# A two-layer decoder trunk on eight cores: the last two head pairs of attention interleaved by query tiles, the convolution's shift loaded before its weights

## The chip, the cores and the metric

The kernel runs on eight cores of one Trainium2 chip. Each core computes one sequence of the batch with the same program; there is no exchange between cores. The time is that of the slowest core, in microseconds (us) on the device.

A core has five engines that run their own instruction streams and meet at semaphores: TensorE (PE in the profile; its weight loads are PEld), VectorE (DVE), ScalarE (ACT), GpSimd (POOL) and SyncE (SP), which only issues transfers here. Matmuls write PSUM, eight banks of 128 x 512 floats.

## The reference, cut to what matters

```
x = short_conv_layer(x)          # layer 0
k, v = split(modulated_norm(x, kv_norm, kv_shift, kv_scale) @ w_kv)
x = stick_breaking_layer(x, k, v)  # layer 1
return rmsnorm(x, final_norm_g)

short_conv_layer:
    shift, scale, gate = split(silu(c) @ mod_w + mod_b, 3)
    h = rmsnorm(x, g) * (1 + scale) + shift
    b_gate, c_gate, u, z = split(h @ w_in, 4)
    y = b_gate * causal_dwconv(c_gate * u, conv_w) * silu(z)
    return x + gate * (y @ w_out)

stick_breaking_layer:  # q, z = split(modulated_norm(x) @ w_qz); 16 heads of 64
    for every block of 128 queries: s = q k^T / 8, causal
        log_beta = log_sigmoid(s); log_1m = log_beta - s
        a = exp(log_beta + sum of log_1m over later keys); o = a @ v
    return x + gate * ((o * silu(z)) @ w_out)
```

One sequence has 2048 positions of 1024 channels. The modulations (shift, scale and gate of three norms, 64 rows of 128 channels) come from one vector c.

## The kernel before

x lies transposed in SBUF, `xT` (128 channels by 8 chunks by 2048 positions, f32). Positions are cut into four tiles `tt` of 512.

**Modulations.** 64 chunks of 512 KB of the modulation weights are streamed by SP through staging buffers (`stage`, line 343) and reduced by VectorE against silu(c) (`reduce_mod`, line 857, busy at line 863). Four of the six buffers lie in the last quarter of `xT`, two in the last quarter of `xn`. `CHUNKS` gives the order: the eight of the convolution's scale, then the eight of its shift, then the rest. From chunk 36 on x's last quarter is loaded (`x_in(3)`), and only the two buffers in `xn` remain. `REDUCES` (line 30) says how many chunks VectorE reduces in which iteration of the convolution.

**Convolution.** 32 iterations `k`, tile `k // 8` and channel block `j = k % 8`. TensorE forms four sums of eight matmuls (line 641) in six banks in turn; ScalarE and VectorE form `y` (lines 765 to 775, 990 to 1010), GpSimd one product (line 440). The norm's shift is not added to x: TensorE multiplies it with the weights (`prep_a`, line 563, from `derb`) and VectorE copies the result as a bias (line 978); without it no sum leaves PSUM. The output sums `out_a` (line 552, bank 6) of a tile are placed by `OUTS` (line 31), their adds to x are made by VectorE (`add_a`, line 901). Eight norms are needed (`NORMS`): of x for the convolution, of its result for attention. For each, ScalarE squares x (line 729, placed by `SQUARES`), TensorE adds the squares over channels in bank 7 (`stats`, line 539), ScalarE takes Ln and Exp (`rsqrt`, lines 738 and 740), and VectorE multiplies (`normalize_a`, line 885, placed by `NORMALIZE`; `normalize_b`, line 895) or GpSimd does (line 448, `POOL_NORMALIZE`).

GpSimd issues the weights: block 0 of `wA` at the start, block 1 when x's first quarter has landed, and the rest of `wA` and `wAo` in one go when chunk 7 has landed. SP issues x's second quarter when weight block 3 has landed, and chunk 16 and later ones when block 7 has.

**Attention.** 160 units, `make_units` (line 85): head pair `jh` of eight, query tile `qt`, key block `b` from the last to the first; the units of one (`jh`, `qt`) are a chain that adds into bank 6. The loop runs over steps `s`, and in each step every engine works on units around `s`: QK of `s + 5` (line 707, and the mask at 713, in banks 0 to 3), the wide exponential of `s + 4` (line 848), two sums over keys (lines 677 and 669, banks 4 and 5), Ln and a second exponential (lines 838 and 833), products on VectorE (lines 1033 to 1055), AV of `s - 1` (line 691). Bank 7 is left for background tasks. The class `Plan` writes their order out: `first`, `early`, `second` and `main` are four places in a step, a task goes on by one of its parts in `first` and in `second`, and only one task holds the bank. Background tasks are the projections k, q, v, z of the next head pairs (lines 600 and 609), and, at the end, the output sums `out` (line 616, add at line 938) and `fin`, the final norm of a query tile (squares, stats, rsqrt, multiply at line 944), after which SP stores the tile. `end_chain` queues the output of a query tile when pair 7 has ended it. `queue_pair` queues the projections of pair `jh + 2` when pair `jh` has ended. What is left after the last step is done in turn, through bank 7.

Of the kernel before, what the change touches and what calls it, by code (L numbers as in the profile page):

```python
# [88 lines left out]

class Plan:  # L90
# [5 lines left out]
    def __init__(self, units, counts):  # L96
# [12 lines left out]
        for s in range(-5, n + 2):  # L109
# [32 lines left out]
    def queue_pair(self, jh, ready):  # L142
        if jh == 0:
            self.add(ready, Task("prep", 0, nsteps=10))
        for tt in range(NTT):
            self.add(ready, Task("k", jh, tt, nsteps=2, after=[self.task[("prep", jh, 0)]] if tt == 0 else ()))
            self.add(ready, Task("q", jh, tt, nsteps=2))
            self.add(ready, Task("v", jh, tt, nsteps=2))
            self.add(ready, Task("z", jh, tt, nsteps=6))
            if tt == 1 and 0 < jh < 7:  # L150
# [963 lines left out]
```

## Time and profile before

| | |
|---|---|
| runs | 1227.0 us median of 3 (1226.42 to 1232.95) |
| profiled execution | 1229.98 us, span 1228.4 us on the slowest core |
| the eight cores | 1212.4 to 1228.4 us, granted clock 0.943 to 0.954 |
| busy over the span | PE 81%, DVE 71%, ACT 66%, POOL 17% |
| moved by DMA | 73.13 MB |

The profile is one execution on the slowest core, core 6. Times are from the span's start. "Idle before" an instruction is followed by what ended it. The granted clock of TensorE is given as a share of 2.4 GHz; its two levels are 1.2 and 2.4. Queue q1 is SP's, q0 is GpSimd's. Shares of busy time are means over stages with different limits, so the stages are read one by one.

### The profile page before, as it was taken

The numbers are of one execution on the slowest core, as the hardware profiler recorded it, in microseconds if no ns is written. First come the engines' busy times: TensorE is split into PE (matmuls) and PEld (weight loads), VectorE is DVE, ScalarE is ACT, GpSimd is POOL, SyncE is SP. The second block draws the span as 40 slices with busy tenths as digits, with TensorE's granted clock in tenths as the row PEclk, the third lists the DMA queues.
The fourth block names the chain that finished last, engine by engine and source line by source line (L and its number), as shares of the span: only waits on it lengthen the run. The fifth ranks groups of instructions, "written<-read, shape, count | busy, mean of one in ns | idle before, by whom it ended". The sixth has DMA issues, their size and how long they took to land.

```text
span 1228.4 us, 19352 instructions; the slowest of 8 cores (1212.4 to 1228.4 us)
## 1 busy us (share of the span) xinstructions
PE 988.9 (81%) x6112; PEld 409.4 (33%) x6112; DVE 873.6 (71%) x1443; ACT 815.7 (66%) x999; POOL 214.0 (17%) x171
## 2 busy tenths in 40 slices
PE   0418988779889996887998988989989889788673
PEld 0103433324334443332433333434333333232221
DVE  0623387586764533899898898988988988978742
ACT  1113433334542534999999999999999999966621
POOL 0302111111145113220111221121112312200000
PEclk9959989979889998999999999999999999999997
DMA  8999334443303001101001010010010100101112
GB/s 206 219 199 206 113 111 131 154 149 109 138 0 69 1 1 28 26 2 35 1 2 35 2 22 15 2 35 2 1 35 2 20 16 1 18 1 69 52 68 87
DMA packets 27907, 73.13 MB, mean 60 GB/s; under 512 B 2080, under 2 KB 2080, under 8 KB 27808
## 3 DMA queue, kind: packets, MB, share of 16 engines
q1 hardware_dynamic: 20896, 50.92, 13.0%
q0 software_dynamic: 6912, 20.97, 9.8%
q8 instruction: 52, 0.85, 0.3%
q14 instruction: 47, 0.39, 0.1%
HBM read 84.47 MB, written 8.39 MB: 76 GB/s over the span
## 4 chain that ended last, share of the span: by engine, by line
PE 47%; ACT 17%; issue 14%; DVE 12%; DMA 7%; SPq 1%; another core or an unknown queue 1%; POOL 1%; ACTq 0%; DVEq 0%; POOLq 0%
PE ps L641 13%; PE ps L600 8%; DMA xT_sb<-modT 5%; ACT scratch_sb L848 5%; PE ps L552 4%; PE ps L616 4%; PE ps L677 4%; ACT scratch_sb L838 4%; PE ps L609 3%; ACT scratch_sb L833 3%; PE ps L691 3%; PE ps L707 2%; DMA xn_sb<-modT 2%; PE ps L669 2%; PE ps L713 2%
## 5 line engine op out<-in xcount | busy, mean ns | idle before, releaser
L848 ACT ACTIVATE scratch_sb<-ps 128x2048 bf16<-128x2048 f32 (+1 forms) x160 | 280.3, 1752 | 20.5 <-PE ps L713 11.8
L600 PE MATMUL ps<-xn_sb,wch_sb 128*128 128x512 bf16 x768 | 184.5, 384 | 10.9 <-DVE xn_sb L895 4.8
L641 PE MATMUL ps<-xn_sb,scratch_sb 128*128 128x512 bf16 x768 | 180.7, 386 | 2.4 <-DVE scratch_sb L990 2.4
L1049 DVE TENSOR_TENSOR scratch_sb<-scratch_sb 128x2048 bf16<-128x2048 bf16 (+1 forms) x160 | 177.8, 1111 | 1.7 <-ACT scratch_sb L833 1.7
L833 ACT ACTIVATE scratch_sb<-ps 128x1024 bf16<-128x1024 f32 (+1 forms) x160 | 158.2, 988 | 26.0 <-PE ps L677 25.6
L838 ACT ACTIVATE scratch_sb<-scratch_sb 128x1024 bf16<-128x1024 bf16 (+1 forms) x160 | 164.4, 1028 | 0.0
L1033 DVE TENSOR_SCALAR scratch_sb<-scratch_sb 128x2048 bf16<-128x2048 bf16 (+1 forms) x160 | 103.2, 645 | 69.4 <-ACT scratch_sb L848 69.4
L471 POOL TENSOR_SCALAR scratch_sb<-scratch_sb 128x512 f32<-128x512 f32 x32 | 68.1, 2129 | 379.3 <-ACT scratch_sb L799 379.3
L1037 DVE TENSOR_TENSOR scratch_sb<-scratch_sb 128x1024 bf16<-128x1024 bf16 (+1 forms) x160 | 125.8, 786 | 0.1
L677 PE MATMUL ps<-scratch_sb,cst_sb 128*128 128x512 bf16 (+1 forms) x320 | 90.1, 363 | 35.7 <-ACT scratch_sb L838 34.4
L707 PE MATMUL ps<-scratch_sb 64*128 64x512 bf16 (+1 forms) x640 | 91.4, 363 | 24.6 <-ACT scratch_sb L848 21.6
L641 PEld LDWEIGHTS ps<-xn_sb,scratch_sb 128*128 128x128 bf16 x768 | 75.8, 99 | 94.1 <-issue 9.4
L600 PEld LDWEIGHTS ps<-xn_sb,wch_sb 128*128 128x128 bf16 x768 | 69.0, 98 | 114.1 <-issue 45.9
L1055 DVE TENSOR_TENSOR scratch_sb<-scratch_sb 128x1024 bf16<-128x1024 bf16 (+1 forms) x160 | 100.9, 631 | 0.3
L641 PE MATMUL ps<-xn_sb,wch_sb 128*128 128x512 bf16 x256 | 73.9, 436 | 32.4 <-DVE xn_sb L885 31.3
L440 POOL TENSOR_TENSOR scratch_sb<-scratch_sb 128x512 f32<-128x512 f32 x32 | 48.7, 1522 | 292.5 <-ACT scratch_sb L775 292.5
L691 PE MATMUL ps<-scratch_sb 128*64 128x512 bf16 (+1 forms) x640 | 95.0, 377 | 0.0
L767 ACT ACTIVATE scratch_sb<-ps,scratch_sb 128x512 f32<-128x512 f32 x32 | 22.0, 688 | 89.2 <-PE ps L641 89.2
L765 ACT ACTIVATE scratch_sb<-ps,scratch_sb 128x512 f32<-128x512 f32 x32 | 21.8, 681 | 88.6 <-DVE scratch_sb L978 61.6
L669 PE MATMUL ps<-scratch_sb,cst_sb 128*128 128x512 bf16 (+1 forms) x256 | 71.1, 360 | 11.3 <-ACT scratch_sb L833 9.6
L863 DVE SCALAR_TENSOR_TENSOR xT_sb<-xT_sb,scratch_sb 128x1024 f32<-128x1024 f32 x24 | 29.9, 1266 | 54.0 <-DMA xT_sb<-modT 53.9
L863 DVE SCALAR_TENSOR_TENSOR xn_sb<-xn_sb,scratch_sb 128x1024 f32<-128x1024 f32 x40 | 50.3, 1273 | 25.1 <-DMA xn_sb<-modT 25.1
(95 smaller groups left out, 1315.2 us busy)
## 6 DMA issues: line engine op xcount, KB each, us to landing
xn_sb<-modT SPq DMA_DIRECT2D x40, 512.0 KB, 4.3
xT_sb<-modT SPq DMA_DIRECT2D x24, 512.0 KB, 15.0
xT_sb<-xT SPq DMA_DIRECT2D x4, 2048.0 KB, 27.0
wch_sb<-wB POOLq DMA_DIRECT2D x16, 512.0 KB, 7.0
outT<-xT_sb SPq DMA_DIRECT2D x4, 2048.0 KB, 7.4
scratch_sb<-wA POOLq DMA_DIRECT2D x12, 512.0 KB, 28.8
wch_sb<-wA POOLq DMA_DIRECT2D x4, 512.0 KB, 12.3
scratch_sb<-wAo POOLq DMA_DIRECT2D x6, 256.0 KB, 73.5
```

The lines of the kernel that those rows point to most:

```text
L600: m = e.matmul(bank(t), lhsT=wch[:, buf, kc, g * 128:(g + 1) * 128], rhs=xn[:, t.tt, kc, :], start=(kc == 0), stop=(kc == 7))
L641: i = e.matmul(ps[:, (4 * k + gi) % 6, :], lhsT=WCH(j)[:, kc, g * 128:(g + 1) * 128], rhs=xn[:, tt, kc, :], start=(kc == 0), stop=(kc == 7))
L677: i = e.matmul(ps[:, 4 + hh, c0_of(u):TT], lhsT=U, rhs=DLb[:, u % NL, hh, c0_of(u):TT], start=first(u), stop=True, skip_group_check=True)
L691: i = e.matmul(ps[hs, 6, c0_of(u):TT], lhsT=Vt[:, jh % 2, 2 * b + par, hs], rhs=Xb[:, u % NX, par, hh, c0_of(u):TT], start=first(u) and pa ...
L707: i = e.matmul(ps[:, 2 * par + hh, c0_of(u):TT], lhsT=kT[hs, jh % 2, k0:k0 + 255:2], rhs=qT[hs, jh % 2, qt * TT + c0_of(u):(qt + 1) * TT], ...
L833: e.activation(out=Pb[:, u % 2, :, c0:TT], in_=ps[:, 4:6, c0:TT], func=AF.Exp, scale=-1.0).then_inc(s_P, 1)
L838: e.activation(out=DLb[:, u % NL, :, c0:TT], in_=DLb[:, u % NL, :, c0:TT], func=AF.Ln, bias=1.0, scale=1.0).then_inc(s_L, 1)
L848: e.activation(out=Xb[:, u % NX, :, :, c0:TT].rearrange("p a b c -> p (a b) c"), in_=ps[:, 0:4, c0:TT], func=AF.Exp, scale=0.125).then_inc ...
L1033: e.tensor_scalar(out=X, in0=X, scalar1=EMAX, scalar2=None, op0=ALU.min).then_inc(s_min, 1)
L1037: e.tensor_tensor(out=DLb[:, v % NL, :, c0_of(v):TT], in0=Xv[:, 1], in1=Xv[:, 0], op=ALU.add).then_inc(s_D, 1)
L1049: e.tensor_tensor(out=Xs, in0=Xs, in1=Pb[:, s % 2, None, :, c0s:TT].to_broadcast([128, 2, 2, TT - c0s]), op=ALU.mult).then_inc(s_A, 1)
L1055: e.tensor_tensor(out=X[:, 1], in0=X[:, 1], in1=F, op=ALU.mult).then_inc(s_T, 1)
```

## The change

In attention, the chains of pairs 6 and 7 are interleaved by query tiles, and pair 7's projections are queued together with pair 6's, with earliest steps of their own. The last output weights go to a freed weight buffer instead of the k buffer, and output sums start three steps after their transfer was issued, two in a step while more than nine entries are queued. `fin` of tiles 0 to 2 is split into a task for the squares, without the bank, and one for the rest. The last tile's output is taken out of the plan: its eight sums go through banks 0 to 5 in turn, with squares and stats close behind, and the tile is stored in four pieces. `sqF` and `rstdF` move to `xn`.

In the convolution, weight block 2 is loaded alone after chunk 7, and the others after chunk 15, the last of the shift. All six staging buffers are used up to chunk 48, and x's last quarter is loaded then. Output sums come two in each of four iterations, squares four in each of two, and the norms of tiles 1 and 2 one iteration earlier; GpSimd's multiplies move from iterations 22 to 27 to 25 to 30.

```diff
-NSTG = 6
+NSTG, XSTG = 6, 48
-REDUCES = {8: 4, 9: 4, 10: 4, 11: 4, 12: 3, 13: 3, 14: 3, 15: 2, 16: 4, 17: 3, 18: 3, 19: 3, 20: 4, 21: 4}
-OUTS = {11: (0, 0, 3), 12: (0, 3, 6), 13: (0, 6, 8), 17: (1, 0, 3), 18: (1, 3, 6), 19: (1, 6, 8), 25: (2, 0, 3), 26: (2, 3, 6), 27: (2, 6, 8)}
+REDUCES = {8: 4, 9: 4, 10: 4, 11: 4, 12: 4, 13: 3, 15: 3, 16: 3, 17: 4, 18: 4, 19: 4, 20: 4, 21: 3}
+OUTS = {8 * tt + k0 + i: (tt, 2 * i, 2 * i + 2) for tt, k0 in ((0, 10), (1, 9), (2, 9)) for i in range(4)}
-SQUARES = {1: 3, 2: 11, 3: 15, 4: 18, 5: 21, 6: 28}
-NORMALIZE = {7: 1, 15: 2, 22: 3}
-POOL_NORMALIZE = {22: (4, 0, 3), 23: (4, 3, 6), 24: (4, 6, 8), 25: (5, 0, 3), 26: (5, 3, 6), 27: (5, 6, 8)}
+SQUARES = {1: 3, 2: 11, 3: 19, 4: 22, 5: 25, 6: 29}
+NORMALIZE = {6: 1, 14: 2, 22: 3}
+POOL_NORMALIZE = {25: (4, 0, 3), 26: (4, 3, 6), 27: (4, 6, 8), 28: (5, 0, 3), 29: (5, 3, 6), 30: (5, 6, 8)}
 def squares_in(k):
-    return [(no, c) for no, k0 in SQUARES.items() for c in {0: (0, 1), 1: (2, 3, 4), 2: (5, 6, 7)}.get(k - k0, ())]
+    return [(no, c) for no, k0 in SQUARES.items() for c in {0: (0, 1, 2, 3), 1: (4, 5, 6, 7)}.get(k - k0, ())]
+WO_STEPS, OUTS_EARLY = 3, 9
 def make_units():
-    return [(jh, qt, b) for jh in range(8) for qt in range(4) for b in range(2 * qt + 1, -1, -1)]
+    chains = [(jh, qt) for jh in range(6) for qt in range(4)]
+    chains += [(6, 0), (6, 1), (7, 0), (7, 1), (6, 2), (7, 2), (6, 3), (7, 3)]
+    return [(jh, qt, b) for jh, qt in chains for b in range(2 * qt + 1, -1, -1)]
...
-            if self.outs and self.outs[0][0] <= s:
+            outs_on = s >= self.wo_at + WO_STEPS
+            if outs_on and len(self.outs) > OUTS_EARLY:
                 self.start(self.outs, s, self.early[s])
             self.advance(self.second[s])
             if self.queue and self.queue[0][0] <= s:
                 self.start(self.queue, s, self.main[s])
-            else:
+                if ("wo", 7, 0) in self.task and self.task[("wo", 7, 0)].done:
+                    self.wo_at = min(self.wo_at, s)
+            elif outs_on:
                 self.start(self.outs, s, self.main[s])
...
+        if jh == 7:
+            order[:8] = [("k", 0), ("q", 0), ("z", 0), ("k", 1), ("q", 1), ("v", 0), ("z", 1), ("v", 1)]
+        for i, (kind, tt) in enumerate(order):
+            if jh == 7:
+                ready = 116 if kind != "v" else 122
...
-        if jh == 7:
+        if jh == 7 and qt < 3:
             outs = [Task("out", jh, qt, jo, nsteps=2) for jo in range(8)]
-            self.outs += [[s + 1, t] for t in outs]
-            self.outs.append([s + 1, Task("fin", jh, qt, nsteps=8, free_at=4, after=outs)])
+            squares = Task("sq", jh, qt, nsteps=3, bank=False, after=outs)
+            self.outs += [[s + 1, t] for t in outs + [squares, Task("fin", jh, qt, nsteps=5, after=[squares])]]
...
-        if qt == 3 and jh + 2 < 8:
+        if qt == 3 and jh + 2 < 7:
             self.queue_pair(jh + 2, s)
+            if jh == 4:
+                self.queue_pair(7, s)
...
             w.wait_ge(s_m[buf_of(7)], 16 * nth_of[7])
-            for j in range(2, 8):
+            load(wA_d, 2, WCH(2), s_w[2])
+            w.wait_ge(s_m[buf_of(15)], 16 * nth_of[15])
+            for j in range(3, 8):
                 load(wA_d, j, WCH(j), s_w[j])
...
-                elif i == 36:
-                    w.wait_ge(s_red, 36)
+                elif i == XSTG:
+                    w.wait_ge(s_red, XSTG)
                     x_in(3)
...
-            w.wait_ge(s_res, 16 * NTT)
+            for c in range(0, 8, 2):
+                w.wait_ge(s_fx, 24 + c + 2)
+                e.dma_start(out=out_d[:, c:c + 2, tl(3)], in_=xT[:, c:c + 2, tl(3)]).then_inc(s_res, 16)
+            w.wait_ge(s_res, 16 * 7)
...
+            for jo in range(8):
+                if jo >= 6:
+                    w.wait_ge(s_xb, 24 + jo - 5)
+                out_b(ps[:, jo % 6, :], 3, jo)
+                if jo >= 2:
+                    stats(11, [jo - 2], sqF)
+            stats(11, [6, 7], sqF)
...
                 for no, k0 in SQUARES.items():
-                    if k == k0 + 4:
+                    if k == k0 + 3:
                         rsqrt(no, rstd[:, no % 2, :])
```

## Rows read from the trace of the kernel before

**Rows 1.** Three stages: stretch, its us, busy us of PE, PEld, DVE, ACT, POOL; granted clock

```profile
155.80:424.80 269.00, 235.20 (x1082) 102.63 (x1081) 176.16 (x272) 105.22 (x205) 62.40 (x45) 0.92 0.31 98
1051.70:1185.40 133.70, 103.67 (x520) 36.18 (x518) 100.96 (x156) 93.24 (x102) 5.02 (x4) 0.97 0.11 36
1185.40:1228.40 43.00, 18.89 (x72) 6.45 (x72) 16.69 (x24) 5.49 (x10) 0.00 (x0) 0.79 0.26 98
```

**Rows 2.** Timeline of TensorE, start: start, us, instructions, idle before

```profile
87.21 0.99 PE L563 MATMUL ps<-derb_sb,wch_sb 128*128 128x1 bf16 x32 [25.41 <-DVE derb_sb L877]
...
107.37 7.07 PE L641 MATMUL ps<-xn_sb,scratch_sb 128*128 128x512 bf16 x32
114.27 0.94 PE L563 MATMUL ps<-derb_sb,scratch_sb 128*128 128x1 bf16 x32
...
123.05 0.59 PE L539 MATMUL ps<-scratch_sb,cst_sb 128*128 128x512 bf16 x1 [6.09 <-ACT scratch_sb L729]
...
159.74 1.91 PE L641 MATMUL ps<-xn_sb,wch_sb 128*128 128x512 bf16 x3 [3.11 <-DVE xn_sb L885]
```

**Rows 3.** Timelines of GpSimd and VectorE: weights issued; last chunk of the shift

```profile
48.52 6.34 POOL L425 DMA_DIRECT2D scratch_sb<-wA  x12 [17.05 <-DMA xT_sb<-modT]
...
85.28 1.23 DVE L863 SCALAR_TENSOR_TENSOR xT_sb<-xT_sb,scratch_sb 128x1024 f32<-128x1024 f32 x1 [6.00 <-DMA xT_sb<-modT]
```

**Rows 4.** DMA from 70 to 86 us: queues, MB, share; x's second quarter

```profile
q0 software_dynamic: 579, 2.11, 74.8%
q1 hardware_dynamic: 578, 1.14, 28.3%
...
xT_sb<-xT SPq DMA_DIRECT2D x1, 2048.0 KB, 51.8
```

**Rows 5.** Timeline of VectorE, iterations 9 and 10: four reductions

```profile
175.57 0.74 DVE L990 SCALAR_TENSOR_TENSOR scratch_sb<-ps,scratch_sb 128x512 f32<-128x512 f32 x1
176.23 1.21 DVE L863 SCALAR_TENSOR_TENSOR xT_sb<-xT_sb,scratch_sb 128x1024 f32<-128x1024 f32 x1
177.37 0.08 DVE L863 DVE_READ_ACCUMULATOR xT_sb<-xT_sb,scratch_sb 128x1 f32 x1
...
183.95 0.75 DVE L990 SCALAR_TENSOR_TENSOR scratch_sb<-ps,scratch_sb 128x512 f32<-128x512 f32 x1
```

**Rows 6.** Timelines of SP, VectorE and TensorE around x's last quarter

```profile
220.73 0.56 SPq L501 DMA_DIRECT2D xT_sb<-xT  x1
...
235.50 1.23 DVE L863 SCALAR_TENSOR_TENSOR xn_sb<-xn_sb,scratch_sb 128x1024 f32<-128x1024 f32 x1 [11.20 <-DMA xn_sb<-modT]
...
248.80 1.91 PE L641 MATMUL ps<-xn_sb,wch_sb 128*128 128x512 bf16 x3 [7.55 <-DVE xn_sb L885]
```

**Rows 7.** Timelines of VectorE, GpSimd and TensorE, iterations 21 to 23

```profile
335.00 5.12 DVE L885 SCALAR_TENSOR_TENSOR xn_sb<-xT_sb,der_sb,scratch_sb 128x512 bf16<-128x512 f32 x3
...
336.17 5.07 POOL L448 TENSOR_TENSOR xn_sb<-xT_sb,scratch_sb 128x512 bf16<-128x512 f32 x3
...
348.22 0.58 PE L539 MATMUL ps<-scratch_sb,cst_sb 128*128 128x512 bf16 x1 [4.58 <-ACT scratch_sb L729]
```

**Rows 8.** Timeline of ScalarE: second exponentials of four steps

```profile
1048.06 1.10 ACT L833 ACTIVATE scratch_sb<-ps 128x1024 bf16<-128x1024 f32 x1
...
1051.67 1.12 ACT L833 ACTIVATE scratch_sb<-ps 128x1024 bf16<-128x1024 f32 x1
...
1080.96 1.02 ACT L833 ACTIVATE scratch_sb<-ps 128x1024 bf16<-128x1024 f32 x1 [0.71 <-PE ps L677]
...
1087.17 1.02 ACT L833 ACTIVATE scratch_sb<-ps 128x1024 bf16<-128x1024 f32 x1 [1.61 <-PE ps L677]
```

**Rows 9.** Tail: timelines of ScalarE and VectorE; loads by median us to landing

```profile
1208.49 4.26 ACT L729 ACTIVATE wch_sb<-xT_sb 128x512 bf16<-128x512 f32 x8 [23.24 <-DVE xT_sb L938]
...
1215.07 5.39 DVE L944 SCALAR_TENSOR_TENSOR xT_sb<-xT_sb,vecs_sb,wch_sb 128x512 f32<-128x512 f32 x8 [6.68 <-ACT wch_sb L740]
...
xn_sb<-modT SPq DMA_DIRECT2D x40, 512.0 KB, 4.3
```

More of the change, by code:

```diff
@@ L144, in queue_pair @@
             self.add(ready, Task("prep", 0, nsteps=10))
[L145 to L150, printed above, removed]
+        order = [(kind, tt) for tt in range(NTT) for kind in "kqvz"]
+        if jh == 7:
[3 more added lines that the diff above has]
+                ready = 116 if kind != "v" else 122
+            self.add(ready, Task(kind, jh, tt, nsteps=6 if kind == "z" else 2, after=[self.task[("prep", jh, 0)]] if i == 0 else ()))
+            if i == 7 and 0 < jh < 7:
                 self.add(ready, Task("prep", jh + 1, nsteps=10))
@@ L523, in sync @@
             for s in range(-5, n + 2):
-                for t, i in plan.first[s] + plan.second[s] + plan.main[s]:
-                    if t.kind == "fin" and i == 7:
+                for t, i in plan.first[s] + plan.early[s] + plan.second[s] + plan.main[s]:
+                    if t.kind == "fin" and i == 4:
                         w.wait_ge(s_fx, t.at["fx"])
                         e.dma_start(out=out_d[:, :, tl(t.tt)], in_=xT[:, :, tl(t.tt)]).then_inc(s_res, 16)
-            w.wait_ge(s_res, 16 * NTT)
+            for c in range(0, 8, 2):
+                w.wait_ge(s_fx, 24 + c + 2)
+                e.dma_start(out=out_d[:, c:c + 2, tl(3)], in_=xT[:, c:c + 2, tl(3)]).then_inc(s_res, 16)
+            w.wait_ge(s_res, 16 * 7)
         def tensor(e):
@@ L553, in out_a, with out_b @@
                 i.then_inc(s_oA, 1)
+            def out_b(dst, tt, jo):
+                for j in range(8):
+                    i = e.matmul(dst, lhsT=WOB(j)[:, jo * 128:(jo + 1) * 128], rhs=gate(j, tt), start=(j == 0), stop=(j == 7))
+                i.then_inc(s_out, 1)
             def prep_a(j):
@@ L613, in part @@
                         w.wait_ge(s_wob, 128)
-                        w.wait_ge(s_oz, 4 * 7 + t.tt + 1)
-                        for j in range(8):
-                            m = e.matmul(bank(t), lhsT=WOB(j)[:, t.jo * 128:(t.jo + 1) * 128], rhs=gate(j, t.tt),
-                                         start=(j == 0), stop=(j == 7))
-                        m.then_inc(s_out, 1)
-                    elif t.kind == "fin" and i in (1, 2, 3):
-                        stats(8 + t.tt, {1: (0, 1, 2), 2: (3, 4, 5), 3: (6, 7)}[i], sqF)
+                        w.wait_ge(s_oz, t.chain)
+                        out_b(bank(t), t.tt, t.jo)
+                    elif t.kind == "fin" and i == 0:
+                        stats(8 + t.tt, range(8), sqF)
                     elif t.kind == "sum" and i == 0:
@@ L851, in scalar @@
                 part(plan.main[s])
+            for c in range(8):
+                w.wait_ge(s_xb, 24 + c + 1)
+                squares(11, [c], sqF)
+            w.wait_ge(s_fx, 16)
+            rsqrt(11, rstdF[:, 1, :])
         def vector(e):
@@ L1061, in vector @@
                     e.tensor_tensor(out=gate(jh, qt), in0=ps[:, 6, :], in1=gate(jh, qt), op=ALU.mult).then_inc(s_oz, 1)
+            for jo in range(8):
+                w.wait_ge(s_out, 24 + jo + 1)
+                add_b(ps[:, jo % 6, :], 3, jo)
+            w.wait_ge(s_rst, 12)
+            finish_norm(3, range(8))
         with nc.Block() as block:
```

80 lines of the change are left out of this document (39 added, 41 removed).

## The prediction

> **What bounds the kernel now.** I read the table of stages first [rows 1]. The convolution's iterations 8 to 31 take 269 us, with TensorE busy for 235 of them at a mean granted clock of 0.92; the last 24 steps of attention take 133.7 us and no engine is busy for more than 104 of them; then come 43 us in which nothing is left but the last query tile's output. So none of the three stages the change touches runs at the speed of its busiest engine: what is to be seen in each is a wait.
>
> The timeline of TensorE [rows 2] shows the start. Iteration 0's sums are done by 62, and the engine then idles 25.4 us for `derb`, the convolution's shift. After iterations 1 to 3 it idles 6.1 us more for squares of x's second quarter, and resumes at 123.05. VectorE's row [rows 3] says why the shift is late: its last chunk is reduced at 85.28, straight after a wait for the transfer. The queues between 70 and 86 [rows 4] show the reason: weights (q0) and the sync queue (q1) pass the same number of packets, but weights take 75% of the engines' time. The second quarter of x, queued behind the shift, needs 51.8 us to land.
>
> From iteration 8 VectorE sets the pace. One iteration with four reductions takes 183.95 - 175.57 = 8.4 us [rows 5], a reduction 177.37 - 176.23 = 1.14 of it, so 8.4 - 4.6 = 3.8 us is its fixed part. TensorE needs 6.9 us for 32 matmuls (107.37 to the next block at 114.27, [rows 2]), so 1.73 for eight and 0.22 for one. Where x's last quarter is loaded, only two of six staging buffers remain: issued at 220.73, it holds the next chunk back until 235.50 [rows 6], and TensorE pays later, 7.55 us before a norm that is due that very moment. Around 335 to 348 [rows 7] three normalizing multiplies take 5.12 us beside GpSimd's own, and TensorE waits 4.58 us for squares that are late behind them.
>
> In attention ScalarE sets the pace: a step without an output sum takes 3.6 us, one with two takes 6.2 [rows 8]. The reason is the single bank 7: a sum of eight matmuls must be added by VectorE before the next may start.
>
> **Start (iterations 0 to 7).** GpSimd issued all weights from block 2 on at 48.5 [rows 3]; now it issues block 2 alone then and holds blocks 3 to 7 and the output weights until chunk 15 has landed. Rates from [rows 4]: q1 alone would move 1.14 MB / (0.283 x 16 us) = 252 GB/s, q0 2.11 / (0.748 x 16) = 176. Chunks 12 to 15 (2.1 MB) are 8.3 us, block 2 (1.05 MB) 6 us, so 62.8; chunks 14 and 15 are issued only as earlier ones are reduced, so I take 67, from 63 to 72. The shift is ready at 69 instead of 87. But what is late next? Blocks 3 to 7 start 18 us later. Block 3 alone takes 6 us and some 3 to start: 76. That also releases x's second quarter, which now has no chunk ahead of it; before, it landed at about 122 (squares and a handover before 123.05), 37 us after the last chunk at 85, so now at 113 (105 by the packet rate of [rows 4], 122 if the total of bytes decides). Blocks 4 to 7 follow every 8 us (1.05 MB at 132 GB/s), 84 to 108, before TensorE wants them. It reaches iteration 4 at about 97, idles for the squares until 114, and gains **9 us** on 123.05 (0 to 17).
>
> **Iterations 8 to 31.** I add up, for each, the larger of TensorE (6.9, 1.73 for an output sum, 0.22 for a stat) and VectorE (3.8, 1.14 for a reduction, 0.7 for an add, 5.4 for eight normalizing multiplies, the price of eight of that form in [rows 9]). With two sums in each of four iterations instead of 3, 3, 2: 8 and 9, 16.8 us; 10 to 13, 43.4; 14 (norm) to 16, 23.7; 17 to 20, 42.5; 21, 7.8; 22 to 24, 22.5; 25 to 28, 43.4; 29 to 31, 25. The sum is 225 us; the same sum over the schedule before is 234, so 35 of its 269 us were stalls. Which go? The norms of tiles 1 and 2 are finished an iteration before TensorE needs them (their longest waits are 3.11 us of [rows 2] and 7.55 of [rows 6]); GpSimd's multiplies move from iterations 22 to 24, where VectorE's norm stands, to 25 to 30; and the rsqrt is no longer wanted in the iteration that starts the next stats (4.58 us of [rows 7], and the slow matmuls after it).
>
> Which stays? Six buffers until chunk 48 move the stall, they don't remove it. x's last quarter is issued when 48 reductions are done, in iteration 17, and chunk 48, whose reduction is the next thing VectorE does, is queued behind it. By [rows 6] that is 14.8 us in which neither `y` nor an add is made. TensorE has six blocks of 1.73 us before it needs the add of iteration 18, as long as VectorE needs in any case, so nearly all 14.8 us lie on the path, with some 2 for slow matmuls afterwards; then two buffers again, 3 us over iterations 18 to 21. 225 + 15 + 2 + 3 = 245, so **24 us** (10 to 36; the upper end if half the stall is hidden).
>
> **Attention.** Pairs 0 to 5 keep their order. Pair 7's sixteen projections move forward to steps 117 to 132, one per step, as now; they stay under ScalarE. The output weights of blocks 6 and 7 are issued at step 133; the sums start at 136 instead of 143, three steps or 11 us later, and a transfer of 512 KB needs 4.3 [rows 9]. The planner's rule gives two sums in steps 136 to 139, 144, 145 and 148, one in ten others, and all of tiles 0 to 2 finished by 158. Priced singly: 24 steps of 3.6 are 86, less 5 for three of half width and 7 for the last four, which lack the wide exponential, half a step's work: 74; seven times 6.2 - 3.6 for two sums, 18; ten times 0.6 for one (half of what one of two costs, less the part that ScalarE covers: an estimate), 6; 24 squares at 4.3 / 8, 13, three rsqrt of some 1.3, 4, and 24 final multiplies at 5.4 / 8, 16 [rows 9]. That is 131 us against 133.7, if nothing overlaps. The other end is the busiest engine: VectorE's 101 us and the 5.4 of eight multiplies that move in from the tail, 106. I take 124, nearer to the sum, because the sum before was as far above its engines: **10 us** (0 to 25).
>
> **Tail.** Before, ScalarE idles 23.2 us while eight sums and adds go through the one bank; squares, stats, rsqrt, multiplies and the store follow in turn [rows 9]. After: 64 matmuls and six stats without a pause, 70 x 0.22, 15.3; the last add and square with their handovers, 1.5; from the last square to the first multiply 2.3 (1212.75 to 1215.07); multiplies, 5.5; the last store of 512 KB, 4.3 by the row of loads of that size. 28.9 against 43, so **14 us** (12 to 16). The store is cut into four pieces of 512 KB. The 2 MB store took 7.9 us from the last multiply to the end, so the cut gains 3.6 if a piece costs what a load does. The Trainium skill ("DMA: Bandwidth & Descriptors", Bandwidth) speaks against it: transfers should be batched to 1 MiB or more; from its fit, 2.0 us and the bytes at 436 GB/s, a piece is an estimated 3.2 us and the uncut store 6.8, so even by the page the last piece ends 3.6 us sooner, because the first three run under the multiplies.
>
> **Sum.** 9 + 24 + 10 + 14 = 57. The profiled execution took 1230.0 us (span 1228.4); the runs' median is 1227.0. 1230 - 57 = 1173; I say 1172.
>
> **Rivals.**
> (a) The start is bound by bytes: nothing won there, and the full 14.8 us stall with its slow matmuls as above plus another 5. 9 + 5 less: 1187. For it: the two queues together fill the DMA engines (74.8 + 28.3%, [rows 4]), so what weights lose, x may not win.
> (b) The one bank still decides in attention, nothing overlaps: 131 to 134, 1180 to 1183. For it: the sum before held to the same rule.
> (c) More overlap: half the stall is hidden (7) and attention takes 112 (12): 1154. For it: all three engines have a quarter of that stage free.
> (d) GpSimd's multiplies still collide, in iterations 25 to 30: 3 us each as in [rows 7], 18 in all, 1190. Against: VectorE has 5 us free in each there. The Trainium skill ("SBUF — State Buffer", Who interferes with whom) says that a VectorE instruction with two SBUF inputs is blocked for as long as a GpSimd instruction that reads SBUF holds the shared port; [rows 7] agree: 5.12 us where three of eight in 5.39 [rows 9] are 2.0.
> (e) The other side. If in steps 136 to 159 each waits as the dearest do (sum, add, squares and multiplies all in turn through bank 7 and the in-order queues), the gains elsewhere, 47 us, are used up when the stage takes 133.7 + 47 = 181 us, 7.5 per step; above 7.8 the kernel is slower. Against: 6.2 us for steps with two sums, and only seven of those.
>
> **Chances.** Forecast 0.5 (1162 to 1184), (a) 0.13, (b) 0.1, (c) 0.17, (d) 0.06, (e) 0.04. The range must reach (c) and (a): 1150 to 1194. About 0.5%, 6 us, is what a measurement of this kernel can tell from no change: faster 0.96, same 0.02, slower 0.02.
>
> **What would show it.** `derb` at 66 to 72 and TensorE resuming at 105 to 118; no wait of matmuls for a norm at the start of iterations 8 and 16; a wait of 10 us or more in iteration 18, behind x's last quarter; iteration 31 ending near 391; last sums starting near 1142, and 29 us from there to the end. I am wrong if x's second quarter lands as late as now, if iteration 17's stall doesn't reach TensorE, or if steps 136 to 159 take more than 135 us.

## The result, and where the time went

The changed kernel takes 1199.8 us (median of five) against 1229.4 us for the kernel before beside it; the ratio is 0.973, with a 95% interval of 0.9692 to 0.9768. In one of the five executions, and in one each of e2, e3, e10 and e11 below, a die ran at a granted clock of 0.81 to 0.89; these are left out of the ratios, and the other four here lie between 1191.3 and 1204.3. The forecast was 1172, in a range of 1150 to 1194. The changed kernel once more (e9, below) took 1192.8, ratio 0.9706 (0.9681 to 0.973). The profiled execution took 1191.5 us, span 1189.9. So the change wins 38.5 us of span where 57 were forecast. Between the medians of the eight cores of the two profiled executions, 1222.2 and 1185.5, it wins 36.7.

The table of stages of the changed kernel answers to [rows 1]; the stretches begin and end at the same instructions.

```profile
154.40:404.40 250.00, 226.73 (x1085) 101.97 (x1084) 177.72 (x268) 105.66 (x206) 60.44 (x45) 0.95 0.37 106
1033.80:1160.20 126.40, 99.49 (x498) 34.17 (x498) 105.36 (x161) 93.57 (x98) 0.00 (x0) 0.96 0.11 41
1160.20:1189.90 29.70, 18.04 (x72) 7.54 (x72) 11.40 (x16) 6.27 (x10) 0.00 (x0) 0.79 0.30 112
```

| part | forecast | before | after | gain |
|---|---|---|---|---|
| start to iteration 8's first matmul | 9 | 155.8 | 154.4 | 1.4 |
| iterations 8 to 31 | 24 | 269.0 | 250.0 | 19.0 |
| from there to step 136 | 0 | 626.9 | 629.4 | -2.5 |
| steps 136 to 159 | 10 | 133.7 | 126.4 | 7.3 |
| tail | 14 | 43.0 | 29.7 | 13.3 |
| span | 57 | 1228.4 | 1189.9 | 38.5 |

**Start.** GpSimd, SP and TensorE in the changed kernel, against [rows 2, 3]:

```profile
66.20 5.28 POOL L438 DMA_DIRECT2D scratch_sb<-wA  x10 [17.51 <-DMA xT_sb<-modT]
...
76.43 0.54 SPq L513 DMA_DIRECT2D xT_sb<-xT  x1
117.71 1.00 SPq L534 DMA_DIRECT2D xn_sb<-modT  x2
...
67.69 0.99 PE L583 MATMUL ps<-derb_sb,wch_sb 128*128 128x1 bf16 x32 [5.43 <-DVE derb_sb L907]
...
121.77 0.58 PE L554 MATMUL ps<-scratch_sb,cst_sb 128*128 128x512 bf16 x1 [23.91 <-ACT scratch_sb L758]
```

The shift came as forecast: `derb` holds TensorE up for 5.43 us instead of 25.41. But the idle time has only moved. SP issues x's second quarter at 76.43, nothing stands ahead of it, and its squares are done so late that TensorE idles 23.91 us and resumes at 121.77, against 123.05 before. Even that 1.3 us is the luck of the core: the profile before shows the core that was latest there. Over the eight cores x's second quarter landed at 111 to 122 before (median 117) and lands at 117 to 121 now (median 120), and `y` of iteration 7, VectorE's last instruction there, has moved from 155.5 to 159.0 in the median. The queues in the stretch in which that transfer is under way, against [rows 4]:

```profile
q0 software_dynamic: 1978, 5.64, 73.3%
q1 hardware_dynamic: 1067, 2.21, 26.8%
```

The transfer has 26.8% of the engines' time (x is nearly all of q1's 2.21 MB), and weights, issued 18 us later than before, keep the rest until the end of it.

**Iterations 8 to 31.** The matmuls' waits for norms at the start of iterations 8 and 16 (3.11 us in [rows 2], 7.55 in [rows 6]) are gone. The wait behind x's last quarter is where it was expected (SP, VectorE, TensorE; compare [rows 6]):

```profile
252.94 0.55 SPq L513 DMA_DIRECT2D xT_sb<-xT  x1
...
270.00 1.23 DVE L893 SCALAR_TENSOR_TENSOR xn_sb<-xn_sb,scratch_sb 128x1024 f32<-128x1024 f32 x1 [17.14 <-DMA xn_sb<-modT]
...
273.31 1.01 PE L567 MATMUL ps<-scratch_sb,wo_sb 128*128 128x512 bf16 x2 [14.48 <-DVE xT_sb L931]
```

**Tail.** Eight sums without a wait for the bank, multiplies, and four stores (TensorE, VectorE; then two rows of the page's list of issues: the three whole tiles and the four pieces, KB each and us to landing). Compare [rows 9], where the multiplies began at 1215.07, 29.7 us after the first sum at 1185.40 [rows 1]; here they begin 20.9 us after it:

```profile
1160.26 1.01 PE L572 MATMUL ps<-scratch_sb,wo_sb 128*128 128x512 bf16 x2 [1.23 <-DVE scratch_sb L1097]
...
1181.18 5.39 DVE L980 SCALAR_TENSOR_TENSOR xT_sb<-xT_sb,vecs_sb,xn_sb 128x512 f32<-128x512 f32 x8 [2.83 <-ACT xn_sb L769]
...
outT<-xT_sb SPq DMA_DIRECT2D x3, 2048.0 KB, 7.3
...
outT<-xT_sb SPq DMA_DIRECT2D x4, 512.0 KB, 3.0
```

### The profile page after: what moved, and what is told of

It is laid out like the page before. It is cut to its first block, busy times and chain, and to the rows that moved or that the text cites. A ratio compares the mean times of both kernels' runs of the same rounds, so it can differ in the third digit from the quotient of the medians.

```text
span 1189.9 us, 19339 instructions; the slowest of 8 cores (1179.5 to 1189.9 us)
## 1 busy us (share of the span) xinstructions
PE 980.5 (82%) x6112; PEld 410.5 (34%) x6112; DVE 879.2 (74%) x1443; ACT 816.1 (69%) x999; POOL 211.6 (18%) x171
## 3 DMA queue, kind: packets, MB, share of 16 engines
q1 hardware_dynamic: 21968, 50.92, 14.3%
q0 software_dynamic: 6912, 20.97, 10.3%
HBM read 84.47 MB, written 8.39 MB: 78 GB/s over the span
## 4 chain that ended last, share of the span: by engine, by line
PE 44%; ACT 16%; issue 14%; DVE 13%; DMA 10%; SPq 1%; POOL 1%; DVEq 0%; ACTq 0%; POOLq 0%
PE ps L620 9%; PE ps L658 8%; ACT scratch_sb L872 5%; PE ps L567 4%; PE ps L572 4%; PE ps L694 4%; DMA xT_sb<-xT 4%; PE ps L629 4%; DMA xT_sb<-modT 4%; ACT scratch_sb L862 3%; ACT scratch_sb L857 3%; PE ps L708 3%; PE ps L724 3%; DMA xn_sb<-modT 2%; PE ps L730 2%
## 5 line engine op out<-in xcount | busy, mean ns | idle before, releaser
L620 PE MATMUL ps<-xn_sb,wch_sb 128*128 128x512 bf16 x768 | 186.2, 386 | 10.9 <-DVE xn_sb L925 4.8
L658 PE MATMUL ps<-xn_sb,scratch_sb 128*128 128x512 bf16 x768 | 178.1, 383 | 0.0
L724 PE MATMUL ps<-scratch_sb 64*128 64x512 bf16 (+1 forms) x640 | 92.5, 367 | 19.3 <-ACT scratch_sb L872 16.2
L658 PE MATMUL ps<-xn_sb,wch_sb 128*128 128x512 bf16 x256 | 66.4, 414 | 16.5 <-DVE xn_sb L915 15.9
L758 ACT ACTIVATE scratch_sb<-xT_sb 128x512 bf16<-128x512 f32 x64 | 35.5, 620 | 64.7 <-DMA xT_sb<-xT 46.0
L796 ACT ACTIVATE scratch_sb<-ps,scratch_sb 128x512 f32<-128x512 f32 x32 | 22.0, 687 | 74.9 <-PE ps L658 74.8
L554 PE MATMUL ps<-scratch_sb,cst_sb 128*128 128x512 bf16 x64 | 26.1, 416 | 56.5 <-ACT scratch_sb L758 56.4
L1080 DVE TENSOR_SCALAR scratch_sb<-scratch_sb 128x1024 bf16<-128x1024 bf16 (+1 forms) x160 | 69.0, 431 | 0.1
```

The lines of the kernel that those rows point to most:

```text
L620: m = e.matmul(bank(t), lhsT=wch[:, buf, kc, g * 128:(g + 1) * 128], rhs=xn[:, t.tt, kc, :], start=(kc == 0), stop=(kc == 7))
L658: i = e.matmul(ps[:, (4 * k + gi) % 6, :], lhsT=WCH(j)[:, kc, g * 128:(g + 1) * 128], rhs=xn[:, tt, kc, :], start=(kc == 0), stop=(kc == 7))
L724: i = e.matmul(ps[:, 2 * par + hh, c0_of(u):TT], lhsT=kT[hs, jh % 2, k0:k0 + 255:2], rhs=qT[hs, jh % 2, qt * TT + c0_of(u):(qt + 1) * TT], ...
```

## Experiments

Eight kernels undo or vary one thing in the changed kernel, e9 repeats it, and e8, e11 and e12 join edits. Times are medians, or the profiled execution where that is said. The kernel before took 1233.6 us beside e1 to e4, 1230.2 beside e5 to e8, 1228.0 beside e9 to e11 and 1234.7 beside e12. Stretches are read from the profiled execution.

### The start: e1, e2, e12

e1 issues x's second quarter right behind the shift's last chunk:

```diff
                 if i == 16:
-                    w.wait_ge(s_w[3], 32)
                     x_in(1)
                     w.wait_ge(s_w[7], 32)
```

> The changed kernel, with x's second quarter issued right behind the shift's last chunk, not after weight block 3 has landed. Theory (the two queues share the engines unevenly: while GpSimd's queue holds weights, the sync queue gets about 65 GB/s, so a transfer that must be early has to move before the weights are there): it is issued at about 60, uses the gap from 62 to 67 in which the DMA engines idle, lands at 80 to 90 instead of 121; TensorE no longer idles the 24 us at 98; weights land later, block 7 at 115 to 125, just as iteration 7 wants it; iteration 8 starts at 132 to 140 instead of 154, and the time is 15 to 22 us below the changed kernel's 1191.5. Rival (only the bytes count): what x wins the weights lose; TensorE waits for blocks 3, 4 and on instead, iteration 8 starts at 150 or later, and the gain is under 5 us.

Measured: 1167.1 us, ratio 0.9467 (0.9425 to 0.951). The timelines of e1 (SP, ScalarE, TensorE):

```profile
60.32 0.80 SPq L513 DMA_DIRECT2D xT_sb<-xT  x1
115.03 0.86 SPq L533 DMA_DIRECT2D xn_sb<-modT  x2
...
99.42 2.18 ACT L757 ACTIVATE scratch_sb<-xT_sb 128x512 bf16<-128x512 f32 x4
...
71.04 0.99 PE L582 MATMUL ps<-derb_sb,wch_sb 128*128 128x1 bf16 x32 [5.70 <-DVE derb_sb L906]
...
131.06 9.23 PE L657 MATMUL ps<-xn_sb,wch_sb 128*128 128x512 bf16 x42
```

The transfer is issued at 60.32 and landed 23.3 us later. The squares follow iteration 3 with no wait for it, TensorE goes from 73 to 155 without a wait, and iteration 8 starts at 131.06, 23.3 us earlier: a little more than the theory had, and the rival, under 5, is out. Weight block 7 is no later for it: chunk 16, which waits for that block, is issued at 115.03 (117.71 without the edit). The queues of e1 from 62 to 72 show how:

```profile
q1 hardware_dynamic: 1480, 2.93, 90.0%
q0 software_dynamic: 56, 0.16, 10.3%
```

SP's queue moves 2.93 MB in 10 us, six times the rate it had beside the weights, and much of it while GpSimd still waits for the shift before it issues more weights, when the changed kernel's DMA engines run dry (nothing moves from 65.6 to 67.2).

e2 puts the weights' order of before back into the changed kernel (blocks 2 to 7 in one go after chunk 7):

```diff
-            load(wA_d, 2, WCH(2), s_w[2])
-            w.wait_ge(s_m[buf_of(15)], 16 * nth_of[15])
-            for j in range(3, 8):
+            for j in range(2, 8):
```

> The changed kernel with the weights' order of before alone put back (blocks 2 to 7 in one go after chunk 7). Theory: the new order is worth next to nothing, since TensorE resumes for x's second quarter at the same time either way: derb back at 85 to 88, TensorE's second idle stretch shrinks from 24 us to about 6, it resumes at 121 to 125, and the time is within 4 us of the changed kernel. Rival: the new order did win the 9 us forecast, and something else in the start ate them: 7 to 10 us slower than the changed kernel.

Measured: 1193.2 us, ratio 0.9659 (0.9607 to 0.9712). TensorE of e2:

```profile
87.48 0.99 PE L580 MATMUL ps<-derb_sb,wch_sb 128*128 128x1 bf16 x32 [23.83 <-DVE derb_sb L904]
...
123.00 0.58 PE L551 MATMUL ps<-scratch_sb,cst_sb 128*128 128x512 bf16 x1 [5.97 <-ACT scratch_sb L755]
```

The wait for `derb` is back, the wait for x's squares shrinks by as much, and TensorE resumes at 123.00. So the new order of weights is worth about 1 us by itself, or nothing: the theory holds.

e12 has the edit of e1 and that of e2 together:

> The first edit (x's second quarter right behind the shift's last chunk) together with the weights' order of before (blocks 2 to 7 in one go after chunk 7). Theory (x is early only if the weights are held back too: while they are in flight the sync queue moves 65 to 71 GB/s, and four chunks of the shift stand ahead of x in it): derb at 85 to 88, x's second quarter at 105 to 120; TensorE waits for derb and hardly for x, iteration 8 starts at 146 to 152 instead of 131, and the time is 1182 to 1190. Rival (the place of x in its queue decides alone): iteration 8 starts at 136 or earlier, 1163 to 1172, as with the first edit.

Measured: 1193.2 us, ratio 0.9654 (0.9601 to 0.9706). TensorE of e12, and its queues from 60 to 82:

```profile
87.86 0.99 PE L579 MATMUL ps<-derb_sb,wch_sb 128*128 128x1 bf16 x32 [25.68 <-DVE derb_sb L903]
...
124.48 0.58 PE L550 MATMUL ps<-scratch_sb,cst_sb 128*128 128x512 bf16 x1 [6.72 <-ACT scratch_sb L754]
```

```profile
q0 software_dynamic: 792, 2.87, 76.7%
q1 hardware_dynamic: 794, 1.53, 25.6%
```

Both were off: issued at 58.20, x's second quarter still lands at 123, and iteration 8 starts at 157.0, later than the theory's 146 to 152. With the weights in flight the two queues pass equal numbers of packets, but weights take three times the engines' time, and the four chunks of the shift stand ahead of x. So iteration 8 starts at 155.7 with neither edit (e2), 154.4 with the weights held back, 157.0 with x first, and 131.1 with both. Neither edit gains anything without the other.

### x's last quarter: e3, e4

e3 has it issued by GpSimd in iteration 17, on its own queue:

```diff
-                    x_in(3)
...
+                if k == 17:
+                    w.wait_ge(s_red, XSTG)
+                    e.dma_start(out=xT[:, :, tl(3)], in_=xT_d[:, :, tl(3)]).then_inc(s_x[3], 16)
```

> The changed kernel with x's last quarter issued by GpSimd in iteration 17, on its own queue, so that chunks 48 and on are not queued behind its 2 MB. Theory (the stall of iteration 18 is one of order in a queue): chunk 48 lands 4 to 8 us after its issue instead of 17, TensorE's 14.5 us wait shrinks below 6, gain 8 to 12 us. Rival (the stall is one of bytes, or GpSimd's queue takes the larger share as it does with weights): chunk 48 still lands 12 us or more after its issue, the wait stays above 10, gain under 4.

Measured: 1192.1 us, ratio 0.9658 (0.9617 to 0.9698). The issue by GpSimd, VectorE and TensorE of e3, and three rows of issues: the two chunks that SP issues from 256.35 on, the next two, issued from 261.50 on, and x's transfer:

```profile
258.50 0.98 POOL L467 DMA_DIRECT2D xT_sb<-xT  x1
...
260.19 1.23 DVE L895 SCALAR_TENSOR_TENSOR xn_sb<-xn_sb,scratch_sb 128x1024 f32<-128x1024 f32 x1 [3.92 <-DMA xn_sb<-modT]
...
275.69 1.23 DVE L895 SCALAR_TENSOR_TENSOR xn_sb<-xn_sb,scratch_sb 128x1024 f32<-128x1024 f32 x1 [11.20 <-DMA xn_sb<-modT]
...
278.39 1.01 PE L569 MATMUL ps<-scratch_sb,wo_sb 128*128 128x512 bf16 x2 [7.83 <-DVE xT_sb L933]
...
xn_sb<-modT SPq DMA_DIRECT2D x2, 512.0 KB, 4.4
...
xn_sb<-modT SPq DMA_DIRECT2D x2, 512.0 KB, 13.4
...
xT_sb<-xT POOLq DMA_DIRECT2D x1, 2048.0 KB, 18.0
```

Half of each theory. Chunk 48 comes at once (VectorE waits 3.92 us for it, not 17.14). But this does not show that the second queue let it pass: GpSimd, busy with a product until then, issues x at 258.50, 2 us after SP has issued chunks 48 and 49. The next two chunks, issued while x's 2 MB are under way (18.0), take 13.4 us instead of 4.4, though they are on another queue; VectorE waits 11.20 us for the first of them, and TensorE still loses 7.83. From `y` of iteration 7 to `y` of 31 it takes 243.4 us, against 246.3 and 249.5 in the two profiles of the changed kernel; but between the cores of one of those executions this stretch differs by 6 and 10 us. The medians of the eight cores are 242.8 against 244.0 and 244.8, so the edit wins 1 to 2 us, as the rival had it. What waits is what is issued while the 2 MB are under way, on either queue; the order of issue decided which chunk that was.

e4 cuts it into four pieces on SP's queue:

```diff
+X3AT = [49, 51, 53, 55]
...
-                    x_in(3)
...
+                if i in X3AT:
+                    c = 2 * X3AT.index(i)
+                    e.dma_start(out=xT[:, c:c + 2, tl(3)], in_=xT_d[:, c:c + 2, tl(3)]).then_inc(s_x[3], 16)
```

> The changed kernel with x's last quarter cut into four pieces of 512 KB, on the sync queue behind chunks 49, 51, 53 and 55. Theory: each piece delays two chunks by 2 to 3 us, which VectorE's other work in the iteration (6 of 10.6 us) covers; the 14.5 us wait becomes waits of 0 to 2 us, gain 9 to 14 us. Rival: with two buffers left every transfer is on the path, four pieces cost 3 us each and more in iterations 18 to 21, and x's squares in iteration 19 wait for the last piece; gain under 5.

Measured: 1185.1 us, ratio 0.9619 (0.9579 to 0.9659). TensorE's waits in e4:

```profile
263.24 0.59 PE L570 MATMUL ps<-scratch_sb,wo_sb 128*128 128x512 bf16 x2 [1.18 <-DVE xT_sb L934]
...
275.35 0.59 PE L570 MATMUL ps<-scratch_sb,wo_sb 128*128 128x512 bf16 x2 [1.59 <-DVE xT_sb L934]
...
284.41 0.58 PE L557 MATMUL ps<-scratch_sb,cst_sb 128*128 128x512 bf16 x1 [3.72 <-ACT scratch_sb L761]
```

One wait of 14.48 has become three of 6.5 us together, the last of them for squares of the last piece. The same stretch takes 236.1 us here and 236.7 in the median of the eight cores: 7 to 8 less than the changed kernel's medians. The theory is right in kind, but the last wait, 3.72, is longer than its "0 to 2 us", and the gain falls short of its 9 to 14.

### The convolution's lists: e10, beside e9

e9 is the changed kernel again.

> The changed kernel once more, unaltered, to have it in the same rounds as the other two: 1190 to 1200 us. x's second quarter lands at 118 to 126, TensorE's wait for it ends at 121 to 127, iteration 18's wait is 11 to 16 us.

It took 1192.8 us; its profiled execution 1194.1, with waits of 23.76 us for x's second quarter and 16.03 in iteration 18. e10 has the lists of before (`REDUCES`, `OUTS`, `SQUARES`, `NORMALIZE`, `POOL_NORMALIZE` and the cut of `squares_in` are the removed lines of the diff), and with them:

```diff
-NSTG, XSTG = 6, 48
+NSTG, XSTG = 6, 36
...
-                    if k == k0 + 3:
+                    if k == k0 + 4:
...
-                if k == 9:
+                if k == 10:
                     add_bias(2, 3)
```

> The changed kernel with the convolution's lists of before (reductions, output sums, squares, norms, GpSimd's multiplies, x's last quarter at chunk 36, rsqrt four iterations after the first square); the start's weights, attention and tail stay changed. Theory (the lists are worth what VectorE's own boundaries show, 263.4 - 246.3, and the 24 us of the forecast came of setting a sum over VectorE's iterations against TensorE's 269): from y of iteration 7 to y of iteration 31 VectorE takes 260 to 267 us again, the whole is 15 to 20 us slower than the changed kernel. Rival (the lists are worth the 24, and something else in the change costs 5): 22 to 27 us slower.

Its profiled execution took 1211.2 us. VectorE's last instruction of iterations 7 and 31 in e10:

```profile
160.63 0.68 DVE L1046 TENSOR_TENSOR scratch_sb<-scratch_sb 128x512 bf16<-128x512 f32 x1
...
427.24 0.69 DVE L1046 TENSOR_TENSOR scratch_sb<-scratch_sb 128x512 bf16<-128x512 f32 x1 [1.23 <-POOL scratch_sb L456]
```

That is 266.6 us, against 249.5 in e9: the lists are worth 17.1, by the medians of the eight cores too (261.9 and 244.8), and the whole is 17 us slower, as the theory had it. The same two instructions in the kernel before and in the changed kernel, 263.4 and 246.3 us apart (263.3 and 244.0 in the median of the cores):

```profile
162.83 0.68 DVE L1010 TENSOR_TENSOR scratch_sb<-scratch_sb 128x512 bf16<-128x512 f32 x1
...
426.21 0.69 DVE L1010 TENSOR_TENSOR scratch_sb<-scratch_sb 128x512 bf16<-128x512 f32 x1 [1.23 <-POOL scratch_sb L440]
```

```profile
160.00 0.69 DVE L1046 TENSOR_TENSOR scratch_sb<-scratch_sb 128x512 bf16<-128x512 f32 x1 [0.17 <-DVE scratch_sb L1039]
...
406.27 0.69 DVE L1046 TENSOR_TENSOR scratch_sb<-scratch_sb 128x512 bf16<-128x512 f32 x1 [0.17 <-DVE scratch_sb L1039]
```

### Attention and tail: e5, e6, e7, e11

e5 has the chains in turn again:

```diff
-    chains = [(jh, qt) for jh in range(6) for qt in range(4)]
-    chains += [(6, 0), (6, 1), (7, 0), (7, 1), (6, 2), (7, 2), (6, 3), (7, 3)]
+    chains = [(jh, qt) for jh in range(8) for qt in range(4)]
```

> The changed kernel with the chains of pairs 6 and 7 in turn again (everything else of the change kept, the tail through six banks too). The output sums of tile 0 can then start at step 143 instead of 136 and two of tile 2, its squares, stats and multiplies are left after the last step. Theory (the interleaving's gain is that the output of tiles 0 to 2 lies under more steps): the stretch from step 136 to the last tile's sums grows from 126.4 us to between 132 and 138, the tail stays at 28 to 31. Rival (the gain of the attention stage comes from the pieces of the norm placed otherwise, and the order of chains adds nothing): 124 to 129.

Measured: 1198.6 us, ratio 0.9752 (0.9719 to 0.9786). TensorE and VectorE of e5:

```profile
1161.22 1.06 PE L571 MATMUL ps<-scratch_sb,wo_sb 128*128 128x512 bf16 x2
...
1163.01 5.39 DVE L979 SCALAR_TENSOR_TENSOR xT_sb<-xT_sb,vecs_sb,xn_sb 128x512 f32<-128x512 f32 x8 [6.67 <-ACT xn_sb L768]
```

Step 136's exponential is at 1029.68, so the stretch to the last tile's first sum at 1161.22 is 131.5 us, and the tail 34.1: tile 2's eight multiplies at 1163.01 stand in VectorE's queue ahead of the adds. Together 165.6 against 156.1: on this core the interleaving is worth 9.5 us, 5.1 of it in the stretch. By the medians of the eight cores (162.8 and 156.5) it is worth 6, and the ranges do not meet (161.4 to 165.6, 156.1 to 158.3). The theory had the stretch at 132 to 138 and the tail unchanged: its reason holds, but the stretch grew less, and part of the price is paid in the tail.

e6 has at most one output sum in a step:

```diff
-WO_STEPS, OUTS_EARLY = 3, 9
+WO_STEPS, OUTS_EARLY = 3, 99
```

> The changed kernel with never more than one output sum in a step (the second place of a step is not used). Three sums of tile 2 and its whole norm are then left after the last step. Theory (a second sum in a step costs 2 us or so, less than the 2.9 us of a sum after the last step): steps 136 to 159 get 10 to 15 us shorter, what is left after them takes 20 to 25 us, so the stretch to the last tile's sums grows from 126.4 to between 131 and 140. Rival (the single bank decides, and a second sum costs a step as much as a sum alone or more): 122 to 128.

Measured: 1200.3 us, ratio 0.9766 (0.973 to 0.9803); by its profiled execution, what it loses to the changed kernel lies ahead of step 136. Its first and last exponential of the stretch (ScalarE), and the last tile's first sum (TensorE):

```profile
1040.64 1.09 ACT L857 ACTIVATE scratch_sb<-ps 128x1024 bf16<-128x1024 f32 x1
...
1143.14 1.02 ACT L857 ACTIVATE scratch_sb<-ps 128x1024 bf16<-128x1024 f32 x1 [6.12 <-PE ps L694]
...
1165.57 0.75 PE L572 MATMUL ps<-scratch_sb,wo_sb 128*128 128x512 bf16 x2
```

From first to last exponential it takes 102.5 us, against 118.95 in the changed kernel (1033.79 to 1152.74): 16.4 less. What is left costs 22.4 instead of 7.5, and the tail 1.4 more. The rival's range holds: 156.1 us both ways. In a step with two sums TensorE is nearly full: 2 x 1.73 us for them and 2.1 for QK, the sums over keys and AV, in the 6.2 of [rows 8]. But the bank is not out of it: in the changed kernel's stretch TensorE's largest group of waits is that of output sums for VectorE's add, 8.3 us in 12 waits. No run gave the sums a second bank, so which of the two sets the price stays open.

e7 stores the last tile in one transfer:

```diff
-            for c in range(0, 8, 2):
-                w.wait_ge(s_fx, 24 + c + 2)
-                e.dma_start(out=out_d[:, c:c + 2, tl(3)], in_=xT[:, c:c + 2, tl(3)]).then_inc(s_res, 16)
-            w.wait_ge(s_res, 16 * 7)
+            w.wait_ge(s_fx, 32)
+            e.dma_start(out=out_d[:, :, tl(3)], in_=xT[:, :, tl(3)]).then_inc(s_res, 16)
+            w.wait_ge(s_res, 16 * 4)
```

> The changed kernel with the last tile stored in one transfer of 2 MB behind the last multiply instead of four of 512 KB. Forecast: the end comes 7 to 8 us after the last multiply instead of 3.3, so the stretch from the last tile's first sum to the end grows from 29.7 to between 33 and 35. Rival (four small transfers cost as much as one large one): 29 to 31.

Measured: 1208.4 us, ratio 0.9832 (0.9792 to 0.9872). TensorE and VectorE of e7, and the row of its store:

```profile
1170.75 1.01 PE L571 MATMUL ps<-scratch_sb,wo_sb 128*128 128x512 bf16 x2 [1.22 <-DVE scratch_sb L1096]
...
1191.67 5.39 DVE L979 SCALAR_TENSOR_TENSOR xT_sb<-xT_sb,vecs_sb,xn_sb 128x512 f32<-128x512 f32 x8 [2.83 <-ACT xn_sb L768]
...
outT<-xT_sb SPq DMA_DIRECT2D x1, 2048.0 KB, 7.2
```

The span ends at 1204.6, 33.9 us after the first sum: 4.2 more, as forecast. (The rest of e7's time lies ahead of the tail.)

e11 is e8 (below) with QK ahead of the background task in each step:

```diff
-                part(plan.main[s])
                 u = s + 5
...
                     i.then_inc(s_qk, 1)
+                part(plan.main[s])
```

> The kernel with both helpful edits, and in each step of attention TensorE makes QK of the unit five steps ahead before the background task, not after it. Theory (in steps with sums ScalarE waits for QK, 13.7 us in 12 waits of steps 136 to 159, because QK stands behind a sum that itself waits for bank 7): these waits go, the stretch from step 136 to the last tile's sums shrinks from 128.2 to between 116 and 124 us, the time is 1147 to 1155. Rival (TensorE is full in these steps, 5.5 us of matmuls in 6.2, and what QK no longer waits for the sums over keys wait for): 126 to 130, time unchanged.

Measured: 1293.2 us, ratio 1.0488 (1.0436 to 1.0541). Both missed the main thing. Steps 136 to 159 with what follows take 131.1 us, near the rival's range; but steps 0 to 135 take 671.4 us instead of e8's 553.3. Waits of QK for the wide exponential (us in total, times, longest us) in those steps, first in e11, then in e8:

```profile
PE ps L725 <- ACT scratch_sb L874: 149.4, 102, 3.5
```

```profile
PE ps L726 <- ACT scratch_sb L874: 14.5, 19, 1.8
```

QK can't start until ScalarE has emptied its banks. The task had filled that time; behind QK it comes after the wait, and pushes the next step's sums back. The old order lets ScalarE wait 13.7 us in 24 steps, and saves 118 in the 136 before them.

### Both edits that helped: e8

e8 joins the edits of e1 and e4.

> Both of the two edits that helped: x's second quarter right behind the shift's last chunk, and x's last quarter in four pieces behind chunks 49 to 55. Theory (two stalls in different places that TensorE pays in full): the gains add, 23 us at the start and 10 at iteration 18, and the time is 1150 to 1160. Rival (what is won early is waited for later, as the modulations' chunks, which begin only when weight block 7 has landed, set VectorE's pace in iterations 8 to 21): 1162 to 1168, no better than the first edit alone.

Measured: 1158.6 us, beside 1230.2 for the kernel before; ratio 0.9465 (0.9382 to 0.9548). TensorE of e8:

```profile
87.22 0.94 PE L585 MATMUL ps<-derb_sb,scratch_sb 128*128 128x1 bf16 x32 [2.08 <-DMA scratch_sb<-wA]
...
129.16 6.21 PE L660 MATMUL ps<-xn_sb,wch_sb 128*128 128x512 bf16 x28
...
248.62 0.59 PE L569 MATMUL ps<-scratch_sb,wo_sb 128*128 128x512 bf16 x2 [3.16 <-DVE xT_sb L933]
```

Iteration 8 starts at 129.16; the longest wait in iterations 18 to 21 is 3.16 us; from `y` of 7 to `y` of 31 it takes 238.1. So the gains add. The one new wait, 2.08 us for a weight block at 87.22, is all that x's early transfer costs on this core. This version beats both kernels.

## Why the prediction missed

**Start: the step that failed.** "Now at 113", for x's second quarter: it landed at 120.8. I took the 37 us that had passed between the shift's last chunk and x's landing, and counted them from the new issue. But they had been measured beside a lighter neighbour: from 85 to 122 of the kernel before, weights had 61.7% of the engines' time (52.0% from 102 on), and q1 moved 3.60 MB. The change starts weight blocks 3 to 7 18 us later, so they fill the DMA engines for all of x's transfer: q1 had 26.8% of their time and moved 2.21 MB, and the transfer took 44.4 us; block 7 landed at 117.7, when chunk 16 is issued, not at 108. That x's second quarter lands as late as before was the first of the three signs of being wrong. Rival (a), nothing won at the start, is what happened there. Its reason, "bound by bytes", is only half right: e1 moves the same bytes and wins 23 us, because it uses the gap that the held-back weights open. The steps before it were right: `derb` at 69 (67.4), x issued at 76 (76.4), TensorE at iteration 4 at 97 (idle from 97.9).

Two things say why weights weigh so much. In e12 q0's 792 packets take 76.7% and q1's 794 take 25.6%. And the page of the changed kernel's profile counts 84.47 MB read from HBM. SP's queue moved 50.92 MB, 8.39 of them output, so 42.53 were read for it; the other 41.94 are twice q0's 20.97. So the weights, f32 in memory and bf16 in SBUF, are read with two bytes for each that lands. That this is what makes their packets dear is an inference; no run changed the type. The Trainium skill ("DMA: Bandwidth & Descriptors", Queues, rings and completion order) says that an engine takes turns between queues packet by packet. The equal counts in [rows 4] and in e12 agree with it. The 1067 and 1978 of the changed kernel from 76 to 121 do not, and no run here shows why; only one transfer was in SP's queue then.

**Iterations 8 to 31: right sum, wrong base.** From `y` of iteration 7 on VectorE takes, by groups: 8 and 9, 16.8 (forecast 16.8); 10 to 13, 43.1 (43.4); 14 to 16, 24.7 (23.7); 17 to 20 with the stall, 60.1 (62.5); 21 to 24, 33.0 (30.3); 25 to 31, 68.6 (68.4): 246.3 against 245. The stall, 14.5 us, was sized right, and reached TensorE. What I subtracted from was wrong: the sum prices VectorE's iterations, but 269 was TensorE's stretch, which starts 7 us before VectorE's, since TensorE runs ahead; VectorE's own was 263.4, and 263.4 - 245 = 18.4 was all that the sum could promise. On VectorE's boundaries the change won 17.1, as e10 beside e9 shows too, and 19.3 in the median of the cores. That the sum came so near is in part luck: 17 to 20 were 2.4 us shorter than forecast, and 21 to 24 2.7 longer.

**To step 136: -2.5, not forecast.** From iteration 31's `y` to step 0's exponential it takes 75.0 us on this core and 71.6 before; the granted clock is 0.91 in the long one, 0.95 before. In the same execution of the changed kernel six of the eight cores take 71.2 to 71.9 and two take 74.8 and 75.0, with the same instructions. That is spread, not the change.

**Attention: 126.4, forecast 124.** Small, and on the side of rival (b), which had 131 to 134. e6 shows that a second sum in a step costs as much as one after the last step. Whether TensorE, nearly full in such a step, or the one bank makes it so is not shown.

**Tail: 29.7, forecast 28.9.** Right within a microsecond; six matmuls of the first sum took 2.77 us, against 1.46 later. Cutting the store was worth 4.2 where 3.6 were forecast (a piece lands after 3.0 us, the whole tile after 7.2).

**Other rivals.** (c) is out: the stall was not half hidden and attention took 126. (d) is out: iterations 25 to 31 took 68.6 us of a forecast 68.4 with GpSimd's multiplies in them. (e) is out at 126 against 181.

Of the 18.5 us missed on the profiled cores, 7.6 lie at the start, 5.0 in the convolution, 2.5 in spread, 2.7 in attention and 0.7 in the tail.

## What to carry to other kernels

Never carry a transfer's time over to another place: look at what will share the DMA engines there, and when a big stream is pushed back, ask which transfer it now lies beside. A gap that is opened must be used: holding the weights back and issuing x early were each worth nothing and together 23 us. Set a sum made from one engine's rows against that engine's own boundaries. The slowest core of an execution is a pick of the worst: before a few us are put down to an edit, compare the medians of all cores (e3's 3 to 6 us on the slowest cores were 1 to 2). And before work is moved in an in-order queue, see which wait it had been filling.

## What the runs showed of the hardware

Beside weights in flight SP's queue moved 2.21 MB in 45 us, and 2.93 MB in 10 us almost without them (0.16 MB): a factor of six in rate, in the changed kernel and in e1. In e3, chunks of 512 KB that SP issued while 2 MB on GpSimd's queue were under way took 13.4 us to land, against 4.4 just ahead of them: a queue of their own did not spare them. Four stores of 512 KB ended 4.2 us earlier than one of 2 MB, as three of them lie under the multiplies.
